# Output projection of a hybrid decoder block: seven instead of six seven-product units in each wide part

**Trace summary.** The page is one execution under the profiler, slowest core; times in us unless marked ns, Lnnn a source line. Parts: engine busy times, 40 slices in busy tenths (PEclk is TensorE's granted clock), DMA queues, the critical chain, the costliest instruction groups (busy, mean ns, idle before and its releaser), DMA issues.

```text
span 2823.1 us, 37542 instructions
## 1 busy us (share of the span) xinstructions
PE 2802.0 (99%) x12654; PEld 2322.8 (82%) x12654; DVE 2152.3 (76%) x2561; ACT 1399.5 (50%) x1604; POOL 12.5 (0%) x37
## 2 busy tenths in 40 slices
PE   9999999999999999999999999999999999999998
PEld 7888888888888888888887888888888888888886
DVE  6666766676667769999998677786868777886886
ACT  6444444344444445565555455454545445554554
POOL 1000000000000000000000000000000000000000
PEclk9999999999999999999999999999999999999999
DMA  7555555555555656566666666665666666666665
GB/s 244 188 180 171 180 177 178 175 178 180 176 175 180 201 180 214 194 204 199 201 201 209 204 214 208 205 210 194 214 209 217 201 211 209 239 207 229 218 218 201
DMA packets 417715, 564.51 MB, mean 200 GB/s; under 512 B 25825, under 2 KB 288594, under 8 KB 417618
## 3 DMA queue, kind: packets, MB, share of 16 engines
q1 hardware_dynamic: 417618, 563.25, 60.8%
HBM read 555.28 MB, written 7.86 MB: 199 GB/s over the span
## 4 chain that ended last, share of the span: by engine, by line
PE 96%; DVE 2%; DMA 0%; DVEq 0%; ACT 0%; issue 0%; SPq 0%; ACTq 0%
PE PS L1514 16%; PE PS L1516 16%; PE PS L1515 16%; PE QL L1659 11%; PE QL L1661 11%; PE QL L1660 11%; PE PS L1659 3%; PE PS L1661 3%; PE PS L1660 3%; PE QL L1558 1%; DMA RP<-in_w_in 0%; PE QL L1536 0%; DVEq L823 0%; PE QL L1554 0%; DVE QS L1222 0%; DVE QF L1200 0%
## 5 line engine op out<-in xcount | busy, mean ns | idle before, releaser
L844 DVE TENSOR_TENSOR QS<-RP,QS 128x1024 fp32r<-128x1024 f32 x516 | 628.4, 1224 | 455.1 <-ACT QS L522 440.4
L522 ACT ACTIVATE QS<-RP 128x1024 fp32r<-128x1024 f32 x484 | 512.2, 1060 | 723.6 <-PE PS L1516 692.1
L1514 PE MATMUL PS<-QS,U 128*128 128x512 f32 x1532 | 606.8, 396 | 1.9 <-DVE QS L844 1.9
L1516 PE MATMUL PS<-QS,U 128*128 128x512 f32 x1532 | 596.9, 390 | 0.0
L1515 PE MATMUL PS<-QS,U 128*128 128x512 f32 x1532 | 596.6, 389 | 0.0
L1659 PE MATMUL QL<-QS,U 128*128 128x512 f32 x1394 | 543.0, 390 | 0.0
L1661 PE MATMUL QL<-QS,U 128*128 128x512 f32 x1394 | 542.3, 389 | 0.0
L1660 PE MATMUL QL<-QS,U 128*128 128x512 f32 x1394 | 542.3, 389 | 0.0
L642 ACT ACTIVATE QS<-QF 128x1024 fp32r<-128x1024 f32 (+1 forms) x238 | 233.5, 989 | 338.0 <-DVE QF L1200 226.0
L1516 PEld LDWEIGHTS PS<-QS,U 128*128 128x128 f32 x1532 | 287.6, 188 | 60.5
L1514 PEld LDWEIGHTS PS<-QS,U 128*128 128x128 f32 x1532 | 287.9, 188 | 58.9 <-DVE QS L844 1.7
(11 more groups left out here) (283 smaller groups left out, 2863.9 us busy)
## 6 DMA issues: line engine op xcount, KB each, us to landing
RP<-in_w_in SPq DMA_DIRECT2D x1024, 256.0 KB
RP<-in_w_in SPq DMA_DIRECT2D x256, 512.0 KB
RP<-in_w_out SPq DMA_DIRECT2D x128, 512.0 KB
RP<-in_w_branch_a SPq DMA_DIRECT2D x64, 512.0 KB
RP<-in_w_branch_b SPq DMA_DIRECT2D x64, 512.0 KB
XR<-in_x SPq DMA_DIRECT2D x16, 256.0 KB, 4.3
XS<-in_x SPq DMA_DIRECT2D x7, 512.0 KB, 6.0
merged_rows<-GA SPq DMA_DIRECT2D x7, 512.0 KB, 6.0
```

The costliest lines, as they stand in the source:

```text
L522: act.activation(WS[s][:, :, 0:OW], RAW[s][:, :, :], ACT.Copy).then_inc(hi_ready, 1)
L844: dve.tensor_tensor(WS[s][:, :, OW:2 * OW], RAW[s][:, :, :], WS[s][:, :, 0:OW], ALU.subtract).then_inc(lo_ready, 1)
L1514: pe.matmul(bank, top, w[:, k, 0:OW], start=at_k == 0, stop=False)
L1516: op = pe.matmul(bank, low, w[:, k, 0:OW], start=False, stop=at_k == n_tiles - 1)
```

**Starting point.**

- time, median of 3: 2826.33 us
- the profiled execution's own time: 2824.87 us
- its span: 2823.1 us
- TensorE (PE) busy: 2802.0 us, 99%
- VectorE (DVE) busy: 2152.3 us, 76%
- ScalarE (ACT) busy: 1399.5 us, 50%
- chain that ended last, by engine: PE 96%, DVE 2%
- granted TensorE clock, mean: 0.999
- output projection, 2490 to 2823 us: PE, DVE, ACT busy: 322.57, 260.88, 169.26 us

**Reference program.**

```python
u = rmsnorm(h, norm_w[layer])
proj = jnp.einsum('btd,dc->btc', u, w_in[layer])            # 4096 -> 24576 columns
...                                                         # recurrence and short convolution
z_a = jnp.einsum('btc,cd->btd', y_a, w_branch_a[layer])
z_b = jnp.einsum('btc,cd->btd', y_b, w_branch_b[layer])
merged = (jax.nn.sigmoid(g_a + gate_bias[layer, 0]) * z_a
          + jax.nn.sigmoid(g_b + gate_bias[layer, 1]) * z_b)
h = h + jnp.einsum('btd,de->bte', merged, w_out[layer])     # this product
return rmsnorm(h, final_norm_w)
```

**Change tried.**

`O_SEVEN` is the number of seven units in each wide part, and `OUT_KINDS` their order. One plain unit at position 14 becomes a seven unit, so that positions 13 and 14 are both seven units and one plain unit, at 15, follows them. A part then has 85 weight blocks instead of 82; the ring places of the following parts (`OUT_PLANS`, `P_SHIFT`) and the counts at which they come free (`P_FREE`) move with it. `HALF_PAIRS` lets the sums of the left operand cover seven pairs, four in the first step and three in the second.

```diff
--- before.py
+++ after.py
@@ -47,7 +47,7 @@
 
 KH = KT // 2
 N_SEVEN = 7
-O_SEVEN = 6
+O_SEVEN = 7
 M_BYTES = 33 * 1024
 QRING = 11
 
@@ -74,11 +74,11 @@
 
 GATE_KINDS = "NNSNSNSNSNSNSNSN"
 GATES = Plan(GATE_KINDS)
-OUT_KINDS = "NNNSNSNSNSNSNSNN"
+OUT_KINDS = "NNNSNSNSNSNSNSSN"
 OUTPUT = Plan(OUT_KINDS)
 TURNS = (0, 4, 1, 5, 2, 6, 3, 7)
 TURN_AT = {3: 0, 5: 1, 8: 2, 10: 3, 13: 4, 14: 5, 15: 6}
-HALF_PAIRS = ((0, 4), (4, 2))
+HALF_PAIRS = ((0, 4), (4, 3))
 GATE_BLOCKS = GATES.blocks - 1
 C_SEVEN = 7
 FIRST_SEVEN = 3
@@ -88,9 +88,9 @@
 CONV_BLOCKS = CONV[0].blocks - 1
 FIRST_GATES = Plan(GATE_KINDS, CONVS * CONV[0].blocks)
 OUT_BLOCKS = OUTPUT.blocks - 1
-P_SHIFT = 3
-P_FREE = (13, 13, 14, 15)
-OUT_PLANS = {0: OUTPUT, 2: Plan(OUT_KINDS, 6), 3: Plan(OUT_KINDS, 6 + OUTPUT.blocks)}
+P_SHIFT = 1
+P_FREE = (14, 15, 15, 15)
+OUT_PLANS = {0: OUTPUT, 2: Plan(OUT_KINDS, 3), 3: Plan(OUT_KINDS, 3 + OUTPUT.blocks)}
 OUT_PARTS = (("S", 0, 0, 0), ("P", 2, 32, 2), ("S", 3, 48, 3), ("S", 5, 80, 5), ("P", 7, 112, 7))
 X_PLACES = ((11, 15, 19, 23, 27, 31), (6, 11, 16, 21, 26, 31))
 XR_COUNT = (96, 48, 192, 144, 240)
```

**Forecast.** The prediction took TensorE to set the pace where the change acts, with added work on VectorE. Its terms were 2826.3 - 2.0 + 3.9 + 1.6 = 2829.8 us, stated as 2829, range 2824.5 to 2831.5.

**Effect.** New time over old: 1.0016, so close to no change.

The changed kernel takes 2830.38 us (median of 20 runs, 2829.51 to 2832.73), the kernel before 2825.80 us (20 runs, 2825.29 to 2827.63). The ratio is 1.0016, with a 95% interval of 1.0010 to 1.0023: it is 4.58 us slower, with less arithmetic to do. The profiled execution took 2830.93 us, its span is 2829.2 us, and the mean granted TensorE clock is 0.999 as before, the upper of the two levels.

The account below looks back on a forecast made before the run.

Parts of the forecast that it names:

- slower by about 3 us: Whole kernel: 2829 us forecast; chance 0.90 of within 0.2%, 0.08 of slower by over 0.2%.
- 2.04 us of matmuls saved: Three wide parts: one block product of 0.68 us less in each, 2.04 us of TensorE work off the path.
- the wait at 1.3 us a part: Second of two adjacent seven units: TensorE waits about 1.3 us for VectorE's blocks in each part, 3.9 us in all.
- 4.52 us after VectorE began: A seven unit on VectorE: its second and third blocks are ready 4.52 us after it begins.
- TensorE wanted the blocks: Second adjacent seven: blocks wanted at X + 10.88, ready at X + 12.13, X being the end of the previous seven.
- 0.8 us off its own sum: Whole kernel: the sum 2829.8 us was stated as 2829, as some waits may be smaller than read.
- a second wait: Start of part 3: the front drain ends some 1.6 us after TensorE has finished the part, once.
- its list of work: VectorE after the last seven: plain unit 2.3 us, early sums 2.9, two chunks 2.4, drain 1.2; 8.8 us together.
- The named way to the other side: VectorE starts the second seven early enough to hide both waits: 2824.3 us; no separate chance given, faster by over 0.2% 0.02.

**Why the prediction was right.**

**The direction and the main cause.** The forecast was slower by about 3 us although work is removed, because waits for VectorE cost more than the work saved. The kernel is 4.58 us slower (2825.80 to 2830.38 us), and the main cause is the two seven units side by side: TensorE then waits for VectorE once in each of the three wide parts, and its stream is 1.63 us late each time, 4.9 us in all, against 3 x 0.68 = 2.04 us of matmuls saved. With the seven units kept but set apart in parts 2 and 3, part 3 began 1.63 us earlier, the whole price of the pair in part 2; with two pairs in each part instead of one there were six waits instead of three, and the kernel took 2835.06 us.

**Why a pair is late.** VectorE is occupied 6.8 us by a seven unit that TensorE works off in 4.76 us. With a plain unit between, the two together give TensorE 10.2 us of work and VectorE 9.1, and VectorE stands idle 1.08 us before the next seven unit until TensorE frees a place in the ring of 11 weight blocks. A second seven unit right after has no such reserve. It can begin only when TensorE has used the third block of the first (VectorE stood idle 0.70 us for that), and its second and third blocks come 4.52 us later, 1.47 us after TensorE wanted them. So about half of the 1.47 us is the ring and half VectorE's own time: had VectorE begun the second unit the moment it ended the first, TensorE would still have waited until 0.77 us after its turn. That last figure is worked out from the rows. No run with a larger ring was made; there the first seven unit could begin earlier too, and how much of the delay would be left is open.

VectorE's low-part subtraction of 128 x 1024 takes 1224 ns in the mean of 516 (`L844`, in the stages before the projection; 1.22 or 1.23 us in the projection). The Trainium skill, page "VectorE: DVE Perf Modes", section on the TRN2 errata, gives a float32 `tensor_tensor` add of N columns as (N + 151)/0.96 ns, measured there at N of 512 and 2048; the estimate by it for 1024 is 1224 ns, and the profile agrees to the nanosecond.

**The term that was mis-sized.** The forecast priced the wait at 1.3 us a part; it cost 1.63. The blocks came when forecast, 4.52 us after VectorE began. The forecast took the end of one matmul (0.39 us long) for the start of the next, but they overlap and follow at 0.227 us, so TensorE wanted the blocks 0.17 us earlier than it said. And starting again costs: after a wait the first matmul takes 0.50 us, and the second follows 0.34 us after it instead of 0.227, with some hundredths more in the steps after that. Three times 0.33 us is 1.0 us. The forecast also took 0.8 us off its own sum (2829.8 to 2829 us) because some waits might be smaller than read; each pair's was larger, and the measured time lies above both figures.

The Trainium skill, page "TensorE: Matmul & The Clock Gate", section "Step-by-step: what each phase is for", says that an isolated matmul cannot hide its drain while one in a stream can. The longer first matmul in this trace agrees in kind. The granted clock was 1.00 in the 5 us before the first of these waits and in the 5 us around it, so it is not a matter of the clock.

**The drain at the end of part 2.** Part 3 can start only when VectorE has emptied the front accumulator banks of part 2 (the front drain). The forecast named a second wait for this, once: after the last seven unit VectorE still has the low parts of one plain unit, the early sums over the accumulators, two chunks of low parts for part 3 and the front drain to do, 8.8 us together, more than TensorE's work leaves time for. They took 8.72 us, and part 3 began 1.24 us late, 1.35 with the restart; the forecast said 1.6. With the front banks drained one chunk earlier the delay fell from 1.24 to 0.10 us and the kernel took 2829.21 us. With the last seven unit one position earlier, so that two plain units end the part, it was gone, though each part then had two pairs.

The wait is as forecast, but its list of work has a part that did not decide. The early sums wait for a copy by ScalarE of what TensorE has accumulated by the sixth product of the last seven unit. That copy ended at 2684.32 and the sums began at 2684.42, just as VectorE came free, so in this kernel the two routes met by chance. With the seven units set apart, VectorE stood idle 1.07 us for the copy, and part 3 was still 1.23 us late. So neither the pair nor the low parts ahead of the sums set the delay: from the start of the seventh product to the first matmul of part 3 it is 7.36 us by way of the copy, the sums, two chunks and the drain (2683.52 to 2690.88), of which 6.41 us are VectorE's, while the seventh product and one plain unit keep TensorE busy for only 6.12 us.

**What was left out.** The forecast took nothing for the sums of the left operand, whose second step grows from two pairs to three. The first matmul of the projection comes 0.68 us later in the changed kernel, 0.51 us later with the longer sums alone, but a later wait for the last merged tile shrinks by 0.46 and 0.50 us. With the longer sums alone the kernel took 2826.35 us beside 2826.25 us for the kernel before.

**The sum.** -2.04 + 3 x 1.63 + 1.35 + 0.22 = +4.4 us from the rows, against 4.58 us measured; the forecast's own sum was -2.0 + 3.9 + 1.6 = +3.5 us. The named way to the other side, VectorE starting early enough to hide both waits, did not come about.

**What to carry to other kernels.**

An exchange of work from the engine that sets the pace to a helper that averages below it can still lose, if the helper's share comes in two portions in a row: compare the helper's time with the pacing engine's over each window of the length of the ring, not over the stage. Price a stop of TensorE by when its stream would have gone on, start to start, plus about 0.15 us here for starting again. Look also at what the helper does in the last units before a border: here a plain unit taken away from the end of a part cost nearly as much as an adjacent pair. And set a helper's list of work against the waits inside it: what stands ahead of a wait for another engine may not count at all.

**What the runs showed that I had not expected.**

Waits of TensorE too short for the view of waits still cost: with the seven units set apart, two of the three delays in part 3 have no wait in brackets, but each matmul is 0.50 us long instead of 0.39 and begins 0.11 us late with the next one 0.11 us late again, 0.22 us each. And the additions fit within the profiled executions to some hundredths of a microsecond: the price of one adjacent pair, from the changed kernel, gave the stretch of the kernel with two pairs in each part as 3.54 us longer, and 3.56 was measured, although two of its six waits are 0.06 us longer than the others, so part of that closeness is luck.
